# Masked product of retention held back a round, its norm's sums moved to GpSimd, and the loads of x reordered around u's weights

## What was changed

In the first stage SyncE loads two rows of x ahead of the wait for u's weights and the other fourteen, with the constants, behind it; GpSimd issues the first two slabs of `ada_w` for the shift and g's weights later among the rows; scaling for u's product goes by pairs of tiles. In retention the masked product of tile i-2 stands in round i between q and k, the norm's smaller sums are on GpSimd ahead of rope's addition, the reciprocal stands between the operations of rope on VectorE, the coefficients of the modulation (`coefs`, before `finalize` on VectorE) are on GpSimd, and the two slabs of `gate_a` are loaded in rounds 8 and 9 instead of behind g's product. The small products use PSUM bank 7 instead of 4.

```diff
+            ct[:, CT_E + 4 * t + h] = EPS / (f * f)
...
+        XAFTER = {0: (4,), 1: (5,), 2: (6, 7)}
+        XAFTER.update({t: (t + 5,) for t in range(3, 11)})
...
-            for t in range(4):
-                x_load(t)
-            eng.dma_start(out=cf[:], in_=cf_d).then_inc(sem["cf"], 16)
-            eng.dma_start(out=pos_i[:], in_=pos_d).then_inc(sem["cf"], 16)
-
-            q.wait_ge(sem["ada1"], 16)
+            x_load(0)
+            x_load(1)
+
+            q.wait_ge(sem["u"], 16)
+            x_load(2)
+            x_load(3)
             eng.dma_start(out=cb[:, 128:CB_N], in_=cb_d[:, 128:CB_N]).then_inc(sem["cb"], 16)
             eng.dma_start(out=cb2[:], in_=cb2_d).then_inc(sem["cb"], 16)
             for t in range(4, NT):
                 x_load(t)
-                if t == 9:
-                    eng.dma_start(out=poolT[:], in_=poolw_d).then_inc(sem["poolw"], 16)
-                    eng.dma_start(out=ct[:], in_=ct_d).then_inc(sem["tabs"], 16)
-                    eng.dma_start(out=maskT[:], in_=mask_d).then_inc(sem["tabs"], 16)
+            eng.dma_start(out=cf[:], in_=cf_d).then_inc(sem["cf"], 16)
+            eng.dma_start(out=pos_i[:], in_=pos_d).then_inc(sem["cf"], 16)
+            eng.dma_start(out=poolT[:], in_=poolw_d).then_inc(sem["poolw"], 16)
+            eng.dma_start(out=ct[:], in_=ct_d).then_inc(sem["tabs"], 16)
+            eng.dma_start(out=maskT[:], in_=mask_d).then_inc(sem["tabs"], 16)
...
-            for t in range(8):
+            for t in range(13):
                 normed(t)
+
             ada_load(0)
-            for t in range(8, 10):
-                normed(t)
             ada_load(1)
-            for t in range(10, 12):
+            for t in range(13, NT):
                 normed(t)
             load(g_s, slab(win_d, 2048), "g")
-            for t in range(12, NT):
-                normed(t)
             load(q_s, slab(win_d, 512), "q")
...
-            q.wait_ge(sem["pe_g"], NT)
-            for g in range(2):
-                load(gate_a[g], slab(win_d, 2560 + g * 1024), f"ga{g}")
             def state(T):
 
                 q.wait_ge(sem["act_kv"], T + 1)
-                q.wait_ge(sem["pe_o"], T)
-                if T:
-
-                    q.wait_ge(sem["dve_gn"], 3 * T)
...
+            def norm_small(T):
+
+                q.wait_ge(sem["dve_bn"], 2 * T + 2)
+                eng.tensor_tensor(out=gva[:], in0=gmv[:, :, 1], in1=ct[:, CT_E + 4 * T:CT_E + 4 * T + 4],
+                                  op=ALU.add).then_inc(sem["pool_gn"], 1)
+                eng.tensor_scalar(out=nmu[:], in0=gmv[:, :, 0], scalar1=-1.0, scalar2=1.0, op0=ALU.mult,
+                                  op1=ALU.mult).then_inc(sem["pool_gn"], 1)
+                if T >= 2:
+                    q.wait_ge(sem["act_on"], T - 1)
+                q.wait_ge(sem["act_gsq"], T + 1)
+                q.wait_ge(sem["pool_gn"], 3 * T + 2)
+                q.wait_ge(sem["dve_gn"], T + 1)
+                eng.tensor_tensor(out=gnb[:, T % 2, :], in0=nmu[:], in1=grs[:, T % 2, :], op=ALU.mult).then_inc(sem["pool_gn"], 1)
+
+            def coefs(t):
...
+            q.wait_ge(sem["tabs"], 32)
             for t in range(NT):
+                if t >= 2:
+                    norm_small(t - 2)
...
+                coefs(t)
...
+                elif t in (8, 9):
+
+                    q.wait_ge(sem["pe_g"], NT)
+                    load(gate_a[t - 8], slab(win_d, 2560 + (t - 8) * 1024), f"ga{t - 8}")
+            norm_small(NT - 2)
...
             w1_load(7)
+            norm_small(NT - 1)
...
-            for t in range(4):
-                x_back(t)
+            x_back(0)
+            x_back(1)
...
-                q.wait_ge(sem["dve_u"], t // 4 + 1)
+                q.wait_ge(sem["dve_u"], t // 2 + 1)
...
+                if t == 1:
+                    x_back(2)
+                    x_back(3)
                 if t:
                     q.wait_ge(sem["cb"], 32)
                     pool(t - 1)
-                if t in (11, 13):
+                if t in (12, 14):
                     q.wait_ge(sem["dve_mod"], 1)
-                    ada_slab(t // 2 - 5, 7)
-                for t_ in TAFTER.get(t, ()):
-                    x_back(t_)
+                    ada_slab(t // 2 - 6, 7)
+                if t >= 2 and t % 2 == 0 and t + 2 < NT:
+                    x_back(t + 2)
+                    x_back(t + 3)
...
-            def outputs(T):
+            def crossed(T):
...
+            def masked(T):
+
+                b_o = 5 + T % 2
+                q.wait_ge(sem["act_v"], T + 1)
                 q.wait_ge(sem["dve_s"], T + 1)
...
             for i in range(NT + 1):
-                if i >= 3:
-                    back_T(i - 3, 4)
                 if i < NT:
                     if i:
                         q.wait_ge(sem["dve_rope"], i)
                     else:
                         q.wait_ge(sem["act_sg"], 14)
                     proj(q_s, i, 0)
+                if i >= 2:
+                    masked(i - 2)
+                if i >= 3:
+                    back_T(i - 3, 4)
...
-                if i:
-                    if i < NT:
-                        scores(i - 1)
-                        outputs(i - 1)
+                if i and i < NT:
+                    scores(i - 1)
+                    crossed(i - 1)
...
+                    if b == 0 and dc == 0:
+                        masked(NT - 1)
...
-            for t in range(4, 8):
-                x_front(t)
             for t in range(NT):
                 q.wait_ge(sem["pe_u"], t + 1)
                 if t >= 4:
                     q.wait_ge(sem["pe_pool"], t - 2)
                 eng.activation(out=u_tok[t % 4][:], in_=ps[:, t % 2, :], func=AF.Copy).then_inc(sem["act_u"], 1)
-                if t + 8 < NT:
-                    x_front(t + 8)
+                for t_ in XAFTER.get(t, ()):
+                    x_front(t_)
...
             def root(T):
-                q.wait_ge(sem["dve_bn"], 3 * T + 3)
-                eng.activation(out=gsq[:], in_=gva[:], func=AF.Sqrt, bias=epsb[:]).then_inc(sem["act_gsq"], 1)
+                q.wait_ge(sem["pool_gn"], 3 * T + 1)
+                eng.activation(out=gsq[:], in_=gva[:], func=AF.Sqrt).then_inc(sem["act_gsq"], 1)
 
             def norm(T):
-                q.wait_ge(sem["dve_gn"], 3 * T + 3)
+                q.wait_ge(sem["pool_gn"], 3 * T + 3)
...
-            def scaled(b):
-
-                q.wait_ge(sem["dve_hT"], 4 * b + 4)
-                if b >= 2:
-                    q.wait_ge(sem["pe_u"], 4 * b - 4)
+            def scaled(n):
+
+                q.wait_ge(sem["dve_hT"], 2 * n + 2)
+                if n >= 4:
+                    q.wait_ge(sem["pe_u"], 2 * n - 6)
+                cols = slice(n % 2 * 256, n % 2 * 256 + 256)
                 for c in range(8):
-                    ins = eng.tensor_scalar(out=hTa[b % 2][:, c, :], in0=hT[:, b, c, :], scalar1=am[:, c:c + 1],
+                    ins = eng.tensor_scalar(out=hTa[n // 2 % 2][:, c, cols], in0=hT[:, n // 2, c, cols], scalar1=am[:, c:c + 1],
                                             scalar2=None, op0=ALU.mult)
                 ins.then_inc(sem["dve_u"], 1)
...
+            def root_r(T):
+                q.wait_ge(sem["act_gsq"], T + 1)
+                if T >= 2:
+                    q.wait_ge(sem["act_on"], T - 1)
+                eng.reciprocal(out=grs[:, T % 2, :], in_=gsq[:]).then_inc(sem["dve_gn"], 1)
...
+                if t >= 2:
+                    root_r(t - 2)
...
-                q.wait_ge(sem["dve_bn"], 3 * T + 2)
-                eng.tensor_tensor(out=gva[:], in0=gmv[:, :, 1], in1=ct[:, CT_F2 + 4 * T:CT_F2 + 4 * T + 4],
-                                  op=ALU.mult).then_inc(sem["dve_bn"], 1)
-
-            def norm_scale(T):
-                q.wait_ge(sem["act_gsq"], T + 1)
-                eng.reciprocal(out=grc[:], in_=gsq[:]).then_inc(sem["dve_gn"], 1)
-                q.wait_ge(sem["dve_gn"], 3 * T + 1)
-                eng.tensor_tensor(out=grs[:, T % 2, :], in0=grc[:], in1=ct[:, CT_F + 4 * T:CT_F + 4 * T + 4],
-                                  op=ALU.mult).then_inc(sem["dve_gn"], 1)
-                q.wait_ge(sem["dve_gn"], 3 * T + 2)
-                eng.scalar_tensor_tensor(out=gnb[:, T % 2, :], in0=gmv[:, :, 0], scalar=-1.0, in1=grs[:, T % 2, :],
-                                         op0=ALU.mult, op1=ALU.mult).then_inc(sem["dve_gn"], 1)
...
+                if i >= 2:
+                    norm_stats(i - 2)
                 if i >= 3:
                     out_evac(i - 3, 4)
-                if i == 8:
-                    finalize()
-                if i >= 2:
-                    norm_stats(i - 2)
-                    norm_scale(i - 2)
+                if i == NT:
+                    root_r(NT - 2)
```

More of the change, by code:

```diff
@@ L25 @@
 CF_N = 192
-CT_DV, CT_F, CT_F2 = 0, 64, 128
-CT_N = 192
+CT_DV, CT_E = 0, 64
+CT_N = 128
 CB_IDENT, CB_POOLA = 0, 128
@@ L48, in _consts @@
             ct[:, CT_DV + 4 * t + h] = gam[h] ** (-e)
```

(121 more changed lines are left out.)

## What the kernel has to compute

```python
mod = silu(c) @ ada_w + ada_b                      # six vectors of 1024
h = rmsnorm(x, mix_pre_g) * (1 + sc_m) + sh_m
u, q, k, v, g, gates = split(h @ w_in)             # 512 wide each, gates 2 x 1024
y_pool = pool_branch(u) @ w_branch_pool            # trailing means of 2, 4, 8, 16, minus u
q, k = rope(q), rope(k)                            # 4 heads of 128
# retention, in chunks of 64 with decay gamma per head:
o = o_intra(scores(q, k) * d_intra, v) + o_cross(q, state)
o_norm = (o - mean(o)) * rsqrt(var(o) + EPS)       # per head and token
y_ret = (silu(g) * o_norm) @ w_branch_ret
merged = sigmoid(gates[0]) * y_pool + sigmoid(gates[1]) * y_ret
x = x + gt_m * rmsnorm(merged @ w_out)
# then a squared-ReLU MLP, 1024 -> 4096 -> 1024, with the same kind of norms
```

## The kernel as it stood

| | before |
|---|---|
| median of 3 runs, us | 950.87 |
| lowest and highest, us | 950.39, 1076.37 |
| profiled execution: its time, us | 951.73 |
| its span on the slowest core, us | 950.2 |
| TensorE busy | 879.7 us, 93% |
| VectorE, ScalarE, GpSimd busy | 45%, 39%, 13% |
| spans of the eight cores, us | 938.6 to 950.2 |

### One profiled run, no edit

How to read it: one execution, slowest core, us unless ns; L and a number is a source line. 1 busy time by engine, 2 the same in 40 slices (tenths; PEclk the granted TensorE clock), 3 DMA queues, 4 the chain that set the end, 5 groups by cost and what they waited for, 6 DMA issues and landing times.

```text
span 950.2 us, 13907 instructions; the slowest of 8 cores (938.6 to 950.2 us)
## 1 busy us (share of the span) xinstructions
PE 879.7 (93%) x4930; PEld 425.5 (45%) x4930; DVE 423.6 (45%) x847; ACT 374.6 (39%) x698; POOL 124.8 (13%) x106
## 2 busy tenths in 40 slices
PE   2489978889989999999999999999999999999996
PEld 1255435445544444444444444444444444444442
DVE  1267545677744445555544513443243333243122
ACT  3352344446662355774633313234132332233101
POOL 3241043646630000000010000000000000000000
PEclk9999998999999999999999999999999999999999
DMA  9999896760087328652199981300222001310021
GB/s 174 224 231 157 113 131 101 125 134 1 2 145 122 67 67 174 181 133 90 67 153 198 209 216 67 110 2 1 89 100 78 1 24 67 110 45 1 1 89 68
DMA packets 53029, 96.63 MB, mean 102 GB/s; under 512 B 2768, under 2 KB 34912, under 8 KB 52960
## 3 DMA queue, kind: packets, MB, share of 16 engines
q0 software_dynamic: 37520, 42.99, 31.0%
q1 hardware_dynamic: 15440, 52.74, 16.2%
HBM read 121.93 MB, written 16.79 MB: 146 GB/s over the span
## 4 chain that ended last, share of the span: by engine, by line
PE 76%; DMA 9%; DVE 8%; issue 3%; ACT 2%; POOL 1%; SPq 0%; DVEq 0%; ACTq 0%; POOLq 0%
PE ps L813 23%; PE ps L849 20%; PE ps L745 10%; PE ps L767 5%; PE ps L756 5%; PE ps L613 3%; DMA adaA<-ada_w 3%; PE ps L833 3%; DMA ada_s<-ada_w 3%; PE ps L558 2%; DMA xf<-x 2%; PE ps L591 2%; PE ps L547 2%; DVE t L1192 1%; DMA stE<-x1d 1%
## 5 line engine op out<-in xcount | busy, mean ns | idle before, releaser
L849 PE MATMUL ps<-w,hidden 128*128 128x512 bf16 x896 | 195.2, 379 | 0.9 <-DVE tmp L1267 0.9
L813 PE MATMUL ps<-h2T,w 128*128 128x512 bf16 x768 | 166.2, 379 | 0.0
L1325 DVE TENSOR_TENSOR hidden<-relu 128x512 bf16<-128x512 f32 x128 | 87.8, 691 | 108.2 <-ACT relu L1044 108.2
L849 PEld LDWEIGHTS ps<-w,hidden 128*128 128x128 bf16 x896 | 87.3, 98 | 104.9 <-issue 1.1
L1044 ACT ACTIVATE relu<-ps 128x512 f32<-128x512 f32 x128 | 76.5, 598 | 137.5 <-PE ps L813 126.4
L813 PEld LDWEIGHTS ps<-h2T,w 128*128 128x128 bf16 x768 | 75.1, 98 | 90.6
L973 ACT ACTIVATE junk<-ps 128x1024 bf16<-128x1024 f32 x32 | 32.8, 1024 | 189.7 <-PE ps L849 120.7
L1262 DVE RECIPROCAL stat<-stat 128x1 f32<-128x1 f32 x32 | 5.2, 163 | 198.6 <-ACT stat L976 198.6
L1001 ACT ACTIVATE esc<-ps,cc 128x512 f32<-128x512 f32 x64 | 42.3, 687 | 51.5 <-PE ps L745 51.3
L745 PE MATMUL ps<-hT,gate_b 128*128 128x512 bf16 x256 | 60.5, 379 | 1.3 <-DVE esc L1293 1.3
L745 PE MATMUL ps<-hT,gate_a 128*128 128x512 bf16 x256 | 60.5, 379 | 0.4 <-DVE esc L1293 0.4
(11 more groups left out here) (164 smaller groups left out, 1067.3 us busy)
## 6 DMA issues: line engine op xcount, KB each, us to landing
w<-w_ff POOLq DMA_DIRECT2D x16, 1024.0 KB, 17.5
xs<-x1d SPq DMA_DIRECT2D x24, 512.0 KB, 4.0
xf<-x SPq DMA_DIRECT2D x16, 512.0 KB, 9.4
xs<-x SPq DMA_DIRECT2D x16, 512.0 KB, 4.4
x1d<-xs SPq DMA_DIRECT2D x16, 512.0 KB, 2.8
out<-xs SPq DMA_DIRECT2D x16, 512.0 KB, 2.9
ada_s<-ada_w POOLq DMA_DIRECT2D x4, 1024.0 KB, 22.3
adaA<-ada_w POOLq DMA_DIRECT2D x4, 1024.0 KB, 13.7
```

The lines of the kernel that those rows point to most:

```text
L813: ins = eng.matmul(ps[:, 4 + f % 2, :], lhsT=w1[s_][:, k, fo:fo + 128], rhs=h_t[:, k, :], start=k == 0, stop=k == 7)
L849: ins = eng.matmul(ps[:, yb + half, :], lhsT=hidden[f // 8][:, f % 8, tl * 128:(tl + 1) * 128], rhs=w2[s_][:, f % 4, half * 512:(half + 1) ...
L1325: eng.tensor_tensor(out=hidden[f // 8][:, f % 8, :], in0=relu_sc[min(b, 1)][f % 2][:], in1=relu_sc[min(b, 1)][f % 2][:], op=ALU.mult).then ...
```

## Forecast, written ahead of the run

TensorE was taken to run matmul to matmul behind about 300 us, and a ScalarE-GpSimd loop to keep the rounds from shortening. Terms -3 - 8 + 5 + 1 = -5 us, rounded to 945 us, range 933 to 955.

## On the chip

The kernel now needs 0.56% more time.

The changed kernel took 957.6 us (median of 4 runs, 957.18 to 959.33). Beside the kernel before on the same chip the ratio is 1.0056, 95% interval 1.0035 to 1.0077: slower by about 5.3 us (0.0056 x 951), where 945 us were forecast, and above the range of 933 to 955. All ratios here are to the kernel before, timed beside the other, and leave out disturbed executions, in which one die runs at a lower clock. The profiled execution took 957.75 us, its slowest core 956.2 us.

A forecast was written before the change was run, and what follows sets the result against it.

The forecast's parts named there:

- 3 us gained in the first stage: Before g's product: TensorE's waits of 19.8 us for scaled rows and 7.2 us for u's weights shrink, net 3 us gained.
- 8 us gained by moving gate_a's loads: First rounds: TensorE's 7.7 us wait for adaA, queued behind gate_a's slabs, goes; 8 us gained with what hangs on it.
- 5 us lost in the rounds of retention: Rounds: mask waits go, but a new loop keeps rounds from shortening; last six lose some 4 us, earlier ones 1 more.
- 1 us lost at the last tile's sums: End of the rounds: the last tile's sums stand behind three DMA issues on GpSimd, 1 us lost.
- once per pair: First stage: part of the waits for rows and weights is paid back at tile 2 and at every pair; not sized separately.
- The early start: First stage: two rows of x and the constants put behind u's weights let u land several us sooner.
- The loop through kvc, GpSimd's state sums, the small sum and ScalarE's root: Rounds: ScalarE's root waits for GpSimd's small sum, behind state sums that wait for kvc; 8.6 us a round.
- The rival: Rounds: GpSimd's small operations cost about 1 us each inside the loop, rounds of 9.6 us, 961 us; no separate chance given.

## Looking back

### Why the prediction was wrong

The forecast was a gain of 5 to 6 us; the change lost 0.56%, about 5.3 us. Its sum had four terms: 3 us gained in the first stage, 8 us gained by moving gate_a's loads, 5 us lost in the rounds of retention, 1 us lost at the last tile's sums. The first failed, and it alone turns the result.

- **The main cause: u's work by pairs.** With the first stage of the kernel before and the changed rounds, the kernel took 0.9969 of the time before (interval 0.9943 to 0.9995). With only the loads of x, constants and slabs changed as well, it took 0.9962 (0.9942 to 0.9982); with only the work by pairs changed as well, 1.0032 (0.9997 to 1.0068); with both, the whole change, 1.0056 (1.0035 to 1.0077). So the pairs cost about 0.63% of 951 us, 6.0 us, with the loads as before, and 0.94%, 8.9 us, with the loads as changed; the order of loads, taken alone, shows no cost beyond the noise. Whether the 0.24% of the whole change above the pairs alone are the loads' is open, since the intervals overlap.
- **The step that failed.** The prediction said that each pair's transposes, evictions and scaling would stand just ahead of its product and that part of the waits for rows and for u's weights, 27 us, would be paid back at tile 2 and "once per pair"; it then counted a net gain of 3 us. The chain was seen rightly, but it was only set off against those waits and never priced from rows, and the end of the stage had no term at all. g's product started 8.7 us later, not 3 us earlier. The parts can be read: the pair's transposes 1.06 us, then two evictions of 0.69 us each and eight scalings on VectorE, against the one product of u and one pooling that TensorE has left meanwhile. The traces show a stall of 0.84 to 0.91 us per pair in the steady stretch. Before, with blocks of four transposed and scaled well ahead, no wait for scaled rows shows at all.
- **Where the pairs lose it.** With the pairs alone changed, tile 9 of u is done at 70.1 us against 70.0 before. Behind it, tiles 9 to 15 take 19.6 us instead of 15.5, with a stall in each of three pairs (1.35, 0.91 and 0.88 us on the slowest core) and one more pair's transposes in that stretch, and from tile 15 to g's product it is 4.4 us instead of 2.3. The last 2.1 us are not due to working by pairs as such: with it the shift and the first modulation of hT were put a tile later on VectorE, behind a pooling for which VectorE stands 2.28 us while what the shift needs is ready. That this part could be had back by itself is read from the trace and was not run.
- **More work for the same rows.** VectorE also does more instructions for the same rows: eight scalings of 256 columns take 1.66 us for a pair, eight of 512 columns took 2.19 us for four tiles (2.59 in the last block). The Trainium skill, page "VectorE: DVE Perf Modes", section "The TRN2 errata — SBUF-src ops pay a fixed extra latency per instruction", says that operations reading SBUF pay a fixed time per instruction, so that many small ones pay it each time; by that, halving the columns does not halve the time, and the trace agrees: 0.21 us against 0.27 us apiece. The line of before:

```profile
48.53 2.19 DVE L1089 TENSOR_SCALAR hTa<-hT,am 128x512 bf16<-128x512 bf16 x8
```

- **The early start was worth nothing.** u's product started 6.5 us earlier (28.7 against 35.2 us), as said, and tile 2 then waited for late rows; at tile 9 both kernels stood at 70 us. With the loads alone changed, u's product started 9.7 us later than before and the time showed no loss. As far as these traces show, the first stage goes by the stream of rows and their work, not by the start of the first tile.
- **The late slabs, a false trail.** After tile 12 TensorE waits 2.35 us for a slab of `ada_w` that is issued later than before. Issued early again in the changed kernel, the wait went, but u's tile 12 was done 2.1 us later (81.5 against 79.4 us), and g's product still started at 96.0 us instead of 96.5; issued late in the kernel before, the slabs cost nothing that shows (0.9986, 0.9969 to 1.0004). A wait at the end of a stretch is not its price.
- **The loads in the first rounds: right.** 8 us were forecast for moving gate_a. From the first product of q to the scores of tile 1 it took 20.3 us instead of 28.9, and 28.5 us again with gate_a alone put back. Of the 8.2 us, about 3.6 us reached the time with that one part undone (1.0094 against 1.0056).
- **The rounds: the sum came out, the split did not.** 5 us were forecast, 4.5 us measured, but in part by luck: 4 us were to fall in the last six rounds and 1 us in the earlier ones, while it was 3.8 us from the scores of tile 1 to those of tile 9 and 0.7 us in the next five rounds. The loop through kvc, GpSimd's state sums, the small sum and ScalarE's root shows in those later rounds: ScalarE stands 3.02 us in a round for the small sum, and TensorE then 0.83 us for the q and k that ScalarE evicts behind the root. It was priced too long, 8.6 us a round against 8.06. From tile 1 to tile 9 TensorE's waits for mask and coefficients (6.0 us, mean of the cores) gave way to 5.0 us for that loop, but its waits for slabs of `ada_w` and for `w_bp` grew from 0.9 to 6.0 us. So these rounds grew by late loads on GpSimd's queue, as the waits read; with gate_a's loads out of rounds 8 and 9 they took 70.9 us instead of 72.7 (68.9 before). The rival, in which GpSimd's small operations would cost about 1 us each, did not come: they take 0.20 us.
- **Behind the rounds.** GpSimd reaches the issue of gate_b at 268.17 us instead of 265.52, though the first product of the gates starts only 0.7 us later on this core, and TensorE waits 3.3 us for it; 1 us was forecast, at another place (the last tile's sums).

### What to carry to other kernels

Before work is cut into finer pieces, add up the chain from the producer's first step to the consumer's start and set it against the work that the consumer has left in between: here 4.07 us against one product and a pooling, a stall of 0.84 to 0.91 us in every pair. Such a stall is hidden for as long as something else sets the pace, here, as it seems, the rows up to tile 9, and comes due behind that. Starting a stage earlier gained nothing here, where the stream of inputs set the pace; look where the two traces stand level again (here tile 9) before a saving at the start is booked, and read what lies behind that place, down to the last step before the next stage. A wait that stands last in a stage is tested by removing it alone: here it went, and nearly all of its time came back elsewhere.

### What the runs showed of the hardware

GpSimd does a `tensor_tensor` of 128x4 f32 in 0.20 us. The norm's small sum on VectorE, of the same size, took 0.59 to 0.77 us in the steady rounds of before, where GpSimd's state sums ran beside it, and 0.16 us at the last tile, where GpSimd did none:

```profile
233.36 0.77 DVE L1214 TENSOR_TENSOR gva<-gmv,ct 128x4 f32<-128x4 f32 x1
...
275.68 0.16 DVE L1214 TENSOR_TENSOR gva<-gmv,ct 128x4 f32<-128x4 f32 x1
```

In the first stage of after TensorE ran at 1.2 GHz, half clock, around its waits for rows (3.17 and 1.14 us) and for their scaling (3.47 us), and in part again behind the wait for the slab, as the windows show (columns as above):

```profile
40.00:50.00 10.00, 6.53 (x37) 4.06 (x37) 3.93 (x14) 4.34 (x9) 2.23 (x2) 0.50 0.67 205
...
80.00:90.00 10.00, 7.65 (x80) 5.07 (x79) 4.32 (x12) 1.19 (x2) 5.47 (x7) 0.83 1.16 164
```

The clock granted from 40 to 50 us is 0.50, and the product of u's tile 2 takes 3.57 us there, against 1.89 us for tile 4 at full clock. So the early start at 28.7 us was also spent in part at half clock. From 80 to 90 us it is 0.83, against 1.00 before, and the product of tile 13 takes 2.77 us: part of what the whole change loses there beyond the pairs alone.
